# A hybrid decoder block: head sums as two rounded products, and one table copy moved ahead of an eviction

**Profile.** One profiled execution on the slowest core, in us unless ns is written; L12 is line 12 of the kernel. 1 busy time (PEld: TensorE's weight loads), 2 busy tenths in 40 slices (PEclk: granted clock), 3 DMA queues, 4 the chain that ended last, 5 costly groups with the idle time before them and its releaser, 6 DMA issues. The chain is left out here.

```text
span 3328.2 us, 69012 instructions
## 1 busy us (share of the span) xinstructions
PE 3156.2 (95%) x25690; PEld 2814.8 (85%) x25690; DVE 1823.2 (55%) x3467; ACT 1269.9 (38%) x2201; POOL 120.5 (4%) x126
## 2 busy tenths in 40 slices
PE   8999999999988888869999979999999999999998
PEld 7989999999977777769998869999888887788887
DVE  7666655555544666653344477666776665212333
ACT  6211126666653444441123344444544443312211
POOL 0000000000001222210000000000000000000000
PEclk9999999999997999979999989999999999999999
DMA  5333345565552333343346713333522222412342
GB/s 158 106 136 117 121 161 187 186 196 185 185 148 66 93 91 91 82 141 136 102 156 199 221 59 109 105 111 105 165 82 82 76 77 71 159 44 75 122 126 89
DMA packets 391251, 409.56 MB, mean 123 GB/s; under 512 B 140352, under 2 KB 332736, under 8 KB 387184
## 3 DMA queue, kind: packets, MB, share of 16 engines
q1 hardware_dynamic: 390096, 408.20, 39.3%
q10 hardware_dynamic: 1056, 0.07, 0.0%
HBM read 260.58 MB, written 147.59 MB: 123 GB/s over the span
## 5 line engine op out<-in xcount | busy, mean ns | idle before, releaser
L2849 PE MATMUL psum<-up_x,up_w_hi 128*128 128x512 f32 (+2 forms) x1540 | 352.6, 351 | 12.7 <-ACT up_w_hi L2870 6.9
L2855 PE MATMUL psum<-up_x,up_w_hi 128*128 128x512 f32 (+2 forms) x1540 | 352.5, 351 | 0.8 <-DVE up_x L3007 0.8
L2852 PE MATMUL psum<-up_x,up_w_lo 128*128 128x512 f32 (+2 forms) x1540 | 351.2, 350 | 0.0
L2849 PEld LDWEIGHTS psum<-up_x,up_w_hi 128*128 128x128 f32 x1540 | 259.6, 190 | 54.3 <-issue 7.0
L2855 PEld LDWEIGHTS psum<-up_x,up_w_hi 128*128 128x128 f32 x1540 | 259.5, 190 | 41.3 <-DVE up_x L3007 1.1
L2852 PEld LDWEIGHTS psum<-up_x,up_w_lo 128*128 128x128 f32 x1540 | 259.6, 190 | 40.6
L2476 PE MATMUL psum<-down_w_hi,down_a_hi 128*128 128x512 f32 x704 | 275.2, 391 | 12.3 <-DVE down_w_lo L2635 12.3
L2476 PE MATMUL psum<-down_w_hi,down_a_lo 128*128 128x512 f32 x704 | 274.8, 390 | 0.0
L2476 PE MATMUL psum<-down_w_lo,down_a_hi 128*128 128x512 f32 x704 | 274.8, 390 | 0.0
L684 PE MATMUL psum<-x_hi,proj_w_hi 128*128 128x416 f32 (+1 forms) x640 | 253.8, 397 | 0.0
L571 PE MATMUL psum<-x_hi,proj_w_hi 128*128 128x416 f32 (+1 forms) x640 | 225.4, 352 | 0.0
(11 more groups left out here) (386 smaller groups left out, 6487.8 us busy)
## 6 DMA issues: line engine op xcount, KB each, us to landing
scratch_hidden<-up_hidden SPq DMA_DIRECT2D x44, 512.0 KB, 2.6
down_a_raw<-scratch_hidden SPq DMA_DIRECT2D x32, 704.0 KB, 6.1
up_weight<-in_w_up_sets SPq DMA_DIRECT2D x42, 512.0 KB, 4.8
up_weight<-in_w_up_sets SPq DMA_DIRECT2D x84, 256.0 KB, 3.4
proj_scan_area<-scratch_s_tab SPq DMA_DIRECT2D x32, 608.5 KB, 3.9
scratch_s_tab<-proj_area SPq DMA_DIRECT2D x16, 1089.0 KB, 4.3
proj_weight<-in_w_in_tiles SPq DMA_DIRECT2D x33, 512.0 KB, 4.7
chunk_pre<-scratch_roles SPq DMA_DIRECT2D x128, 128.0 KB, 2.7
```

The source lines that it names most:

```text
L2849: nc.tensor.matmul(out, w_hi[:, q % 7, k, :], x_hi(phase, step)[:, k, cols], start=opens and k == 0, stop=False, skip_group_check=True)
L2852: nc.tensor.matmul(out, w_lo[:, q % 7, k, :], x_hi(phase, step)[:, k, cols], start=False, stop=False, skip_group_check=True)
L2855: mm = nc.tensor.matmul(out, w_hi[:, q % 7, k, :], x_lo(phase, step)[:, k, cols], start=False, stop=closes and k == K4 - 1, skip_group_che ...
```

**Timings so far.**

- median of 3 runs: 3323.84 us (3323.81 to 3327.25)
- profiled execution: 3330.02 us, its span 3328.2 us
- mean granted TensorE clock: 0.978
- PE busy: 3156.2 us (95%)
- DVE busy: 1823.2 us (55%)
- ACT busy: 1269.9 us (38%)
- head sums on PE (L591 and L601): 128 records of about 0.38 us each, 64 sums

**Computes.**

```
hn = rms_norm(h, norm_mix_pre);  proj = hn @ w_in
...
w_log = -softplus(-(w0 + tanh(wd) @ w_up)) - 0.5
a = sigmoid(a0 + ad @ a_up)
g = sigmoid(gd) @ g_up
kk = heads(k * k_k)
kk = kk / maximum(norm(kk, axis=-1, keepdims=True), 1e-12)
k = k * (1 + (a - 1) * k_a)
...
bonus = sum(r_h * k_h * r_k, axis=-1, keepdims=True) * v_h
```

**Change tried.** Two things are changed.

**Head sums.** `heads` becomes an fp32r tensor and each head sum becomes two rounded products that add up in PSUM: `heads` by a high part and `heads` by a low part. The high part is a ScalarE `Copy` of the operand into a new fp32r tensor `part_hi`, the low part a VectorE subtraction written in place of the operand (`lows` lies at the addresses of `fields`). There is one `part_hi` for all sums, so the copy for a norm sum waits for the bonus sum before it (`bonus_summed`) and the copy for a bonus sum for the norm sum before it (`norm_summed`). TensorE waits for each part by a semaphore of its own. The mask of `cumulate` becomes bf16. The diff is cut to its core:

```diff
-        mask, heads, one_less = sb("mask", [P, WIDEST]), sb("heads", [P, P]), sb("one_less", [P, PAIRS])
-        fields = (even_fields, odd_fields)
+        mask, heads_t, one_less = sb("mask", [P, WIDEST], BF16), sb("heads", [P, P], F32R), sb("one_less", [P, PAIRS])
+        part_hi = sb("part_hi", [P, WIDEST], F32R)
+        heads = heads_t[:]
+        fields, lows = (even_fields, odd_fields), (even_lows, odd_lows)
...
             def sum_norm(s, t, span, q, j, n, first):
                 after(pe, bonus_ready, s)
-                pe.wait_ge(kk_squared, s + 1)
-                nc.tensor.matmul(psum[:, ROLE_BANKS[1 - q], 0:n], heads[:], fields[q][:, A_AT, 0:n], start=True, stop=True).then_inc(norm_summed, 1)
+                pe.wait_ge(square_hi, s + 1)
+                nc.tensor.matmul(psum[:, ROLE_BANKS[1 - q], 0:n], heads, part_hi[:, 0:n], start=True, stop=False)
+                pe.wait_ge(square_lo, s + 1)
+                nc.tensor.matmul(psum[:, ROLE_BANKS[1 - q], 0:n], heads, lows[q][:, A_AT, 0:n], start=False, stop=True).then_inc(norm_summed, 1)
...
             def sum_bonus(s, t, span, q, j, n, first):
                 pe.wait_ge(g_ready, s + 1)
-                pe.wait_ge(rk_ready, s + 1)
-                nc.tensor.matmul(psum[:, ROLE_BANKS[q], 0:n], heads[:], fields[q][:, RK_AT, 0:n], start=True, stop=True).then_inc(bonus_summed, 1)
+                pe.wait_ge(rk_hi, s + 1)
+                nc.tensor.matmul(psum[:, ROLE_BANKS[q], 0:n], heads, part_hi[:, 0:n], start=True, stop=False)
+                pe.wait_ge(rk_lo, s + 1)
+                nc.tensor.matmul(psum[:, ROLE_BANKS[q], 0:n], heads, lows[q][:, RK_AT, 0:n], start=False, stop=True).then_inc(bonus_summed, 1)
...
             def tile(m, i, v, kind):
                 split(m + 1, 1 - v)
+                turned_first = isinstance(m, int) and m == ONE_BUILD - 1
+                if turned_first:
+                    tables(2)
...
                     for k, place in builds_of(m):
-                        if n == place:
+                        if n == place and not (turned_first and k == 2):
                             tables(k)
...
             def squared_key(s, t, span, q, j, n, first):
...
+                after(act, bonus_summed, s)
+                if first and s == 0:
+                    act.wait_ge(tab_stored, 16 * TAB_DMAS * BUILDS)
+                act.wait_ge(kk_squared, s + 1)
+                nc.scalar.activation(part_hi[:, 0:n], fields[q][:, A_AT, 0:n], ACT.Copy).then_inc(square_hi, 1)
...
+            def high_rk(s, t, span, q, j, n, first):
+                act.wait_ge(norm_summed, s + 1)
+                act.wait_ge(rk_ready, s + 1)
+                nc.scalar.activation(part_hi[:, 0:n], fields[q][:, RK_AT, 0:n], ACT.Copy).then_inc(rk_hi, 1)
...
                 copy_of_g(*even)
+                high_rk(*even)
...
                 copy_of_g(*odd)
+                high_rk(*odd)
...
+            def low_square(s, t, span, q, j, n, first):
+                dve.wait_ge(square_hi, s + 1)
+                V.tensor_tensor(lows[q][:, A_AT, 0:n], fields[q][:, A_AT, 0:n], part_hi[:, 0:n].bitcast(F32), ALU.subtract).then_inc(square_lo, 1)
+
+            def low_rk(s, t, span, q, j, n, first):
+                dve.wait_ge(rk_hi, s + 1)
+                V.tensor_tensor(lows[q][:, RK_AT, 0:n], fields[q][:, RK_AT, 0:n], part_hi[:, 0:n].bitcast(F32), ALU.subtract).then_inc(rk_lo, 1)
...
                 split(m + 1, 1 - v)
+                if not is_first(m):
+                    low_rk(*odd_before(m, i, v))
                 cumulate(*even)
                 if not is_first(m):
                     bonus_of(*odd_before(m, i, v))
                     roles_of(*odd_before(m, i, v))
+                low_square(*even)
                 scan(2 * t, 0)
                 key_of(*even)
                 cap_norm(*even)
+                low_rk(*even)
                 cumulate(*odd)
                 scan(2 * t + 1, 1)
                 bonus_of(*even)
+                low_square(*odd)
                 roles_of(*even)
                 key_of(*odd)
                 cap_norm(*odd)
...
                 odd = unit_of(TILES - 1, LAST, 1, ODD)
+                low_rk(*odd)
                 bonus_of(*odd)
                 roles_of(*odd)
```

More of the change, by code:

```diff
@@ L164, in norm_in_projection @@
         gate_row = sb("gate_row", [P, T])
+        with ExitStack() as rounded:
+            odd_lows = rounded.enter_context(nc.sbuf_tensor(f"{name}_odd_lows", [P, FIELDS, WIDEST], F32R))
         odd_fields = sb("odd_fields", [P, FIELDS, WIDEST])
         decay_low, gate_low = sb("decay_low", [P, WIDEST]), sb("gate_low", [P, WIDEST])
+        with ExitStack() as rounded:
+            even_lows = rounded.enter_context(nc.sbuf_tensor(f"{name}_even_lows", [P, FIELDS, WIDEST], F32R))
         even_fields = sb("even_fields", [P, FIELDS, WIDEST])
         scan_area = sb("scan_area", [P, TWO * TAB_ALL + (TWO + 4) * N + 2])
-        mask, heads, one_less = sb("mask", [P, WIDEST]), sb("heads", [P, P]), sb("one_less", [P, PAIRS])
-        fields = (even_fields, odd_fields)
+        mask, heads_t, one_less = sb("mask", [P, WIDEST], BF16), sb("heads", [P, P], F32R), sb("one_less", [P, PAIRS])
+        part_hi = sb("part_hi", [P, WIDEST], F32R)
+        heads = heads_t[:]
+        fields, lows = (even_fields, odd_fields), (even_lows, odd_lows)
         def carve(*shapes, area=area):
@@ L1237, in scan_begins @@
                 dve.wait_ge(tab_stored, 16 * TAB_DMAS * BUILDS)
-                V.memset(heads[:], 0.0).then_inc(zeroed, 1)
+                V.memset(heads.bitcast(F32), 0.0).then_inc(zeroed, 1)
                 V.memset(mask[:], 1.0).then_inc(zeroed, 1)
@@ L1241, in scan_begins @@
                 dve.wait_ge(zeroed, 2)
-                V.memset(heads[0:64, 0:64], 1.0).then_inc(constants_ready, 1)
-                V.memset(heads[64:128, 64:128], 1.0).then_inc(constants_ready, 1)
+                V.memset(heads[0:64, 0:64].bitcast(F32), 1.0).then_inc(constants_ready, 1)
+                V.memset(heads[64:128, 64:128].bitcast(F32), 1.0).then_inc(constants_ready, 1)
                 V.memset(mask[:, N_META:WIDEST:CHUNK], 0.0).then_inc(constants_ready, 1)
```

4 lines of the change are left out of this document (2 added, 2 removed).

**Predicted.** TensorE was taken to bound the gate stage and the projection stretch before it. Terms -10.6 + 0.2 + 1.6 - 6.1 gave -14.9 us, from the median 3323.84 to 3308.9 us; range 3304 to 3316.

**Outcome.** New time over old: 0.995, so faster.

Over five runs of each the changed kernel took 3308.94 us (3306.27 to 3312.24) and the kernel before 3327.25 (3323.81 to 3329.66): a ratio of 0.995, with a 95% interval of 0.9938 to 0.9961, so 13 to 21 us less. Two later groups of runs gave 0.9946 (0.9933 to 0.996) and 0.9938 (0.9922 to 0.9955). The profiled execution took 3308.43 us (span 3306.6).

What follows compares the result with a forecast made beforehand.

Steps and rivals of the forecast that it cites:

- What bounds the kernel: Gate stage and projection stretch before it: TensorE is the bound, busy 438.02 of 440.00 and 378.46 of 386.00 us.
- Head sums in the middle tiles: 14 middle gate tiles: two rounded products cost 0.24 instead of 0.43 us, saving 10.6 us (9.5 to 11.8).
- The tight place: Even unit's norm sum: VectorE's low part is ready 0.57 us before TensorE wants it, 0.35 in the second tile.
- First tile: First gate tile: ScalarE's added copy adds 0.42 us, the chain starts 0.20 earlier, so it loses 0.2 us.
- Last tile: Last gate tile: new 1.8 us wait for the low part, 0.6 given back; stage ends 1.6 us later (1.0 to 3.0).
- Table copy: Projection gap at 172 to 180 us: ScalarE's third-table copy goes before an eviction, store leaves 5.7 us earlier, gain 6.1.
- the nearest case: End of the first gate tile, where the clock fell; so the table gap's 1.3 us half-clock loss was kept.
- The sum: Whole kernel: -10.6 + 0.2 + 1.6 - 6.1 = -14.9 us, giving 3308.9 us against the median.
- the swallowed gain: Rival at the table: the store lands no earlier or VectorE meets another wait; 3315.0 us, chance 0.08.
- the late low part: Rival in every loop tile: low part late past the spare, about 3317 us at 0.75 us past; chance 0.06.
- Exposed weight loads: Rival at the head sums: each waiting half pays its 0.19 us load, a pair costs 0.62; 3331.2 us, chance 0.07.

Runs made afterwards that it cites:

- the kernel with three steps: Changed kernel with three more VectorE subtractions in front of the even square's low part in the 14 middle gate tiles; 3320.05 us.
- e3: Changed kernel with the last gate tile's even norm sum one program step later, beside the sum for g; 3306.9 us in one run.
- e1: Kernel before with only the table copy moved ahead of the eviction; 3317.49 us, ratio 0.9966.
- e4: Changed kernel without the low products and VectorE's subtractions, each head sum the high part alone; 3303.47 us, ratio 0.9926 to the kernel before.
- e7: Changed kernel with turned tables built before VectorE's store wait, last tile's even norm sum later, first tile's odd w sum earlier; 3303.79 us, ratio 0.9924 to kernel before.
- e11: Changed kernel with turned tables built before VectorE's store wait and first tile's odd w sum one step earlier, last tile as in the changed kernel; 3305.44 us.

**Why the prediction was right, and where it was not.**

- **What bounds the kernel**: right. TensorE's stream sets the end in both stretches, and what was taken from it arrived.
- **Head sums in the middle tiles**: -10.6 forecast, -10.79 measured, the same in all eight kernels with full pairs and no added step (424.98 or 424.99 us). The pair's price of 0.24, taken from the up-projection, is what the tile shows, and the high part alone gives 0.119 for a half. The estimate of 0.109 us from the Trainium skill ("TensorE: Matmul & The Clock Gate", "Back-to-back issue gap"), whose formula is for the gap of a matmul by itself, is a little low for these products; the row was the better source.
- **The tight place**: right. The spare of 0.57 counts 0.14 us until TensorE answers. Here TensorE answers VectorE in 0.05 (637.13 to 637.18 in the kernel with three steps), so the 0.69 us of the tile shown are a spare of 0.64; in the second tile 0.35 was forecast, and the low part ends 0.45 ahead, a spare of 0.40. That one more step of 0.34 us costs next to nothing and three cost 0.8 us a tile shows that it was this slot, and that the cover was worth naming.
- **First tile**: +0.2 forecast, +0.30 measured. The waits of 0.56 and 1.41 became 1.29 and 1.33.
- **Last tile**: +1.6 forecast, +1.49 measured. The new wait of 1.8 stands in the trace as 0.32 for the high part, which the sum had overlooked as a separate wait, and 0.98 for the low one, 1.3 together; between the high and the low start lie 1.33 us. The size came out nearly right although the wait was shorter: the 0.6 us that the later sums were to give back is not seen (e3 has no such wait and still ends 0.23 later than the kernel before).
- **Table copy**: -6.1 forecast, -7.90 measured, past the good end of 7.4. This is the term that was mis-sized, in two places. The larger is the clock: the step that failed is the choice to keep its fall "by the nearest case", the end of the first gate tile, and so to count nothing of the 1.3 us that the eight products behind the gap had lost. The clock stayed full there in all eleven kernels with the move. The nearest case is no rule even for itself: the clock stayed full at the end of the first tile in e1, with the waits of the kernel before, and in e4, e7 and e11. The smaller is the wait: measured from the third table product, the fourth comes 6.30 us earlier (21.13 to 14.83 us behind it) where the prediction had 5.71 (178.28 to 172.57), so that 0.16 us of waiting is left and not 0.75. The table products behind it took 2.51 us instead of the 2.86 at half clock, as the prediction's 6.06 has it. The 6.30 itself was composed otherwise than forecast: the store left 5.3 us earlier instead of 5.7, but its eight issues took 3.60 us instead of 4.60. Why they are issued faster there is open: they took 4.60 and 4.24 us in the two kernels with the copy in its old place and 3.59 or 3.60 in the eleven with the move, but in the changed kernel's trace the same eight took 3.62 for the first table, at 120 us, and 5.13 for the second, at 141.
- **The sum**: -14.9 forecast, -16.9 by the stretches. That the forecast of 3308.9 lies on the measured 3308.94 is luck: the median of 3323.84 against which the sum was set was 3.4 us below the 3327.25 of the larger group of runs, the change was worth 2.0 us more, and code that did not change gave the other 1.4. The range held either way.
- **Rivals**: the swallowed gain and the late low part did not happen (e1; the spare of 0.64). The price of the second had a slip: 0.75 us past the spare in 14 tiles is 10.5 us, which by the prediction's own sum ends near 3319.4 and not 3317; the kernel with three steps, some 0.6 us past it in the tile shown, took 3320.05. Exposed weight loads were wrong for halves whose part is there and in part right for one that waits: in the kernel with three steps the load began 0.72 us late, and the next product came 0.11 us later for it. The Trainium skill's same page ("Architectural detail: the array is 16× 32×32, not 1× 128×128") has loads pulled ahead of matmuls in flight; the trace agrees where the part is there in time (at 632.18 the load starts 0.11 us ahead of its product, beside the high one), and no longer where the product waits (both at 637.18).

**What to carry to other kernels.**

When an operand is split so that a product runs at the rounded price, find for each half the engine slot that makes it and compare its end with the moment at which TensorE wants it: here a spare of 0.64 us stood between a gain of 11 us and none. Short programs at the first and last turn of a loop have an order of their own, and need a place of their own for the new step; one step later was worth 1.26 us. When a gap on TensorE is closed, count the half-speed products behind it as part of the gain, but as a separate term with both ends, since the clock does not fall every time.

**What was not expected of the hardware.**

- The same wait of 1.41 us at the end of the first gate tile, with the same instructions around it, left the clock at 0.50 in the kernel before and at 1.00 in the one with the table copy alone; the tile differed by 1.67 us. The same wait of 2.29 us ahead of the `mixout` products did so too, in thirteen executions: twelve products took 2.8 us in five of them and 4.1 to 4.4 in eight.
- A product that waits for its moving operand also holds back its own weight load: in all 14 middle tiles of the kernel with three steps the load of the even square's low part began with the product, at the end of the wait, and the product after it came 0.22 or 0.23 us behind it instead of 0.12.
- From the first chunk product to the end, unchanged code took 2338.4 to 2346.3 us in thirteen profiled executions, while the 14 middle gate tiles of the kernels that share their code repeated within 0.01 us. A difference of a few microseconds in one span is best read by stretches.
